# FFN pass of a hybrid decoder layer: kept halo columns, spread norm stages, gating on GpSimd, and a block ahead of each down projection

## The edit

- `hal`, two SBUF buffers of 2 columns for each of the 44 halves: in quarters 0 to 2 ScalarE copies the last two columns of each half into it behind `tap`, and signals `f_c0` with that copy. In quarters 1 to 3 the narrow matmuls are gone, and L1666 and L1670 read `hal`. In quarter 0 the narrow matmuls stay and VectorE copies their result into `hal`. `f_ha`, its copy and its wait are gone.
- `u2tok` is doubled. The norm uses Square, Ln and Exp on ScalarE and one multiply on VectorE. Behind hidden blocks 2 and 12 (`SQ_AT`) two token blocks are squared and scaled together; the transposes follow behind blocks 3, 4, 13, 14 (`TR_AT`), into one bank of 1024 columns each, and the copies into `u2T`, one for each token block, behind blocks 4, 5, 14, 15 (`EV_AT`).
- In quarters 1 to 3 the gate is done by GpSimd.
- `F_STEPS`: block 0 of the next quarter stands ahead of each down projection, on TensorE, ScalarE and VectorE. `f_last` carries the two-block wait of `tap` over the quarter's end.

```diff
-    u2tok = sb("u2tok", [128, D], BF16)
+    u2tok = [sb("u2tok%d" % i, [128, D], BF16) for i in range(2)]
+    hal = [sb("hal%d" % i, [128, 88]) for i in range(2)]
...
-    NORM_AT = {2: 0, 7: 1, 12: 2, 17: 3}
+    SQ_AT = {2: (0, 1), 12: (2, 3)}
+    TR_AT = {3: 0, 4: 1, 13: 2, 14: 3}
+    EV_AT = {fc + 1: c for fc, c in TR_AT.items()}
...
+    def f_last(qi, fc):
+        n = qi * NFC + fc - 2
+        return f_ac(n // NFC, n % NFC) if n >= 0 else None
+    F_STEPS = [("fc", qi, fc) for qi in range(NQ) for fc in range(NFC)]
+    for qi in range(NQ):
+        F_STEPS.insert(F_STEPS.index(("fc", qi + 1, 0)) + 1 if qi + 1 < NQ else len(F_STEPS), ("dn", qi, 0))
...
             for gv in range(2):
                 wo = gv * 128
-                bh = ringB.take(q, ("hh", qi, fc, gv), (f_cv, (qi, fc, gv)))
+                if qi == 0:
+                    bh = ringB.take(q, ("hh", fc, gv), (f_hc, (fc, gv)))
+                    for dk in range(8):
+                        ins = e.matmul(bh[:, 510:512], wu[fc][:, dk, wo:wo + 128], u[:, dk, 0:2], start=(dk == 0), stop=(dk == 7))
+                    p_hh.done(ins, (fc, gv))
                 bm = ringB.take(q, ("up", qi, fc, gv), (f_cv, (qi, fc, gv)))
-                for dk in range(8):
-                    ins = e.matmul(bh[:, 510:512], wu[fc][:, dk, wo:wo + 128], u[:, dk, 0:2], start=(dk == 0), stop=(dk == 7))
-                p_hh.done(ins, (qi, fc, gv))
...
+        def square(*cis):
+            for ci in cis:
+                h, ld = h_of("n", ci)
+                q.wait_ge(*ld)
+                if ci >= 2:
+                    q.wait_ge(*p_fx[ci - 2])
+                f_sq.done(e.activation(out=u2tok[ci % 2][:, :], in_=h[:, :], func=AF.Square, accum_out=st2[ci % 2][:, 0:1]), ci)
+            for ci in cis:
+                s = st2[ci % 2]
+                ins = e.activation(out=s[:, 2:3], in_=s[:, 0:1], func=AF.Ln, scale=1.0 / D, bias=kc[:, EPS:EPS + 1])
+                f_ln.done(ins._wait_ge(*f_sq[ci]), ci)
+            for ci in cis:
+                s = st2[ci % 2]
+                f_rs.done(e.activation(out=s[:, 1:2], in_=s[:, 2:3], func=AF.Exp, scale=-0.5)._wait_ge(*f_ln[ci]), ci)
...
+                ins = e.activation(out=cA2[s][:, :], in_=m[:, :], func=AF.Identity, bias=cb[:, col:col + 1], scale=cw[:, 3 * col:3 * col + 1])
+                ins._wait_ge(*p_up[qi, fc, gv])
+                if qi + 1 < NQ:
+                    ins = e.activation(out=hal[(qi + 1) % 2][:, 2 * col:2 * col + 2], in_=m[:, 510:512], func=AF.Copy)
+                f_c0.done(ins, (qi, fc, gv))
...
-                m, h = ringB["up", qi, fc, gv], ringB["hh", qi, fc, gv]
+                m, h = ringB["up", qi, fc, gv], hal[qi % 2][:, 2 * col:2 * col + 2]
+                if qi == 0:
+                    f_hc.done(e.tensor_copy(out=h, in_=ringB["hh", fc, gv][:, 510:512])._wait_ge(*p_hh[fc, gv]), (fc, gv))
...
-                ins = e.scalar_tensor_tensor(out=b[:, 0:1], in0=h[:, 511:512], scalar=w1, in1=a[:, 0:1], op0=ALU.mult, op1=ALU.add)
+                f_c1h.done(e.scalar_tensor_tensor(out=b[:, 0:1], in0=h[:, 1:2], scalar=w1, in1=a[:, 0:1], op0=ALU.mult, op1=ALU.add), (qi, fc, gv))
...
-                ins = e.scalar_tensor_tensor(out=a[:, 0:2], in0=h[:, 510:512], scalar=w2, in1=b[:, 0:2], op0=ALU.mult, op1=ALU.add)
+                ins = e.scalar_tensor_tensor(out=a[:, 0:2], in0=h, scalar=w2, in1=b[:, 0:2], op0=ALU.mult, op1=ALU.add)
...
     def ffn_pool(e, q):
...
+        for qi in range(1, NQ):
+            q.wait_ge(*p_dn[4 * qi, 1])
+            for fc in range(NFC):
+                s = 2 * ((qi * NFC + fc) % 2)
+                q.wait_ge(*f_cv[qi, fc, 1])
+                f_ap.done(e.tensor_tensor(out=actT[:, fc, :], in0=cB2[s][:, :], in1=cA2[s + 1][:, :], op=ALU.mult)._wait_ge(*f_si[qi, fc]), (qi, fc))
```

More of the change, by code:

```diff
@@ L1613, in norm @@
                 q.wait_ge(*p_up[(ci - 1) // 4 - 2, NFC - 1, 1])
-            for hlf in range(2):
-                ins = e.activation(out=u2T[k][:, hlf * 4:(hlf + 1) * 4, cols],
-                                   in_=ringT["fx", ci, hlf][:, 0:512].rearrange("p (k t) -> p k t", k=4)[:, :, src], func=AF.Copy)
-                f_uT.done(ins._wait_ge(*p_fx[ci, hlf]), (ci, hlf))
+            ins = e.activation(out=u2T[k][:, :, cols], in_=ringT["fx", ci][:, :].rearrange("p (k t) -> p k t", k=8)[:, :, src], func=AF.Copy)
@@ L1630, in silu @@
         def silu(qi, fc):
-            s = 2 * (fc % 2)
+            s = 2 * ((qi * NFC + fc) % 2)
             f_si.done(e.activation(out=cB2[s][:, :], in_=cA2[s][:, :], func=AF.Silu)._wait_ge(*f_cv[qi, fc, 0]), (qi, fc))
         q.wait_ge(*ld_cf["end"])
-        for ci in range(5):
-            norm(ci)
-        for qi in range(NQ):
-            for fc in range(NFC + 1):
-                if fc < NFC:
-                    tap(qi, fc)
-                if fc > 0:
-                    silu(qi, fc - 1)
-                if fc in NORM_AT and qi + 1 < NQ:
-                    norm(5 + 4 * qi + NORM_AT[fc])
+        for ci in range(6):
+            if ci < 5:
+                square(ci)
+            if ci > 0:
+                evac(ci - 1)
@@ L1645, in ffn_act @@
+        for kind, qi, fc in F_STEPS:
+            if kind == "fc":
+                tap(qi, fc)
+                if block_before(qi, fc):
+                    silu(*block_before(qi, fc))
+                if qi + 1 < NQ and fc in SQ_AT:
+                    square(*(5 + 4 * qi + c for c in SQ_AT[fc]))
+                if qi + 1 < NQ and fc in EV_AT:
+                    evac(5 + 4 * qi + EV_AT[fc])
+            elif qi == NQ - 1:
+                silu(qi, NFC - 1)
         pass_end(e, q, "act", 2)
```

105 lines of the change are left out of this document (48 added, 57 removed).

## What the kernel has to compute

```python
u = rms_norm(h, norm2_w[layer])
h = h + conv_ffn(u, w_up[layer], conv_w[layer], conv_b[layer], w_down[layer])

def conv_ffn(u, w_up, conv_w, conv_b, w_down):
    hid = u @ w_up
    hid = (hid * conv_w[0] + shift_right(hid, 1) * conv_w[1]
           + shift_right(hid, 2) * conv_w[2] + conv_b)
    gate, val = jnp.split(hid, 2, axis=-1)
    return (jax.nn.silu(gate) * val) @ w_down
```

## The kernel as it stood

| what | value |
|---|---|
| time, median of 3 runs | 3169.31 us (3166.23 to 3211.84) |
| profiled execution | 3168.08 us |
| its span, slowest core (7) | 3166.5 us, the cores 3149.3 to 3166.5 |
| mean granted clock of TensorE, core 7 | 0.812 |
| busy over the span | PE 2215.6, DVE 1710.1, ACT 1728.7, POOL 632.8 us |
| load of a token block (`hb<-hmid`, x33) | median 3.3 us from issue to landing |
| one-element Ln (L717) and Exp (L719) on ScalarE | 294 and 203 ns |
| table loads in the FFN pass | 13 at L1610, 13 at L1632, 1283 ns each |

### One profiled run, no edit

How to read it: one execution, slowest core, us unless ns; L and a number is a source line. 1 busy time by engine, 2 the same in 40 slices (tenths; PEclk the granted TensorE clock), 3 DMA queues, 4 the chain that set the end, 5 groups by cost and what they waited for, 6 DMA issues and landing times.

```text
span 3166.5 us, 87741 instructions; the slowest of 8 cores (3149.3 to 3166.5 us)
## 1 busy us (share of the span) xinstructions
PE 2215.6 (70%) x36740; PEld 1348.1 (43%) x36740; DVE 1710.1 (54%) x2899; ACT 1728.7 (55%) x3341; POOL 632.8 (20%) x1100
## 2 busy tenths in 40 slices
...
DMA packets 57025, 119.46 MB, mean 38 GB/s; under 512 B 7008, under 2 KB 30560, under 8 KB 56640
## 3 DMA queue, kind: packets, MB, share of 16 engines
...
## 4 chain that ended last, share of the span: by engine, by line
PE 44%; ACT 21%; DVE 21%; issue 9%; DMA 3%; DVEq 0%; SPq 0%; ACTq 0%; POOL 0%; POOLq 0%
PE pb L499 10%; PE pcq L532 6%; PE pcq L1582 4%; PE pcq L1574 3%; PE pcq L1222 2%; PE pb L1231 2%; ACT utok L716 2%; DVE TT L937 2%; PE pb L1182 2%; PE pb L1574 2%; DVE NL L926 2%; DVE cB L1665 1%; DVE hd L1665 1%; PE pbf L550 1%; DVE At L910 1%
## 5 line engine op out<-in xcount | busy, mean ns | idle before, releaser
L499 PE MATMUL pb<-uT,w_in_bf 128*128 128x256 bf16 (+2 forms) x1872 | 354.3, 349 | 45.4 <-ACT lwbuf L727 31.7
L499 PEld LDWEIGHTS pb<-uT,w_in_bf 128*128 128x128 bf16 x1872 | 187.2, 107 | 194.2 <-issue 95.9
L736 ACT ACTIVATE tmp<-pb,pc 128x256 f32<-128x256 f32 (+2 forms) x234 | 131.9, 567 | 248.0 <-PE pb L499 246.5
L937 DVE TENSOR_TENSOR TT<-pcq,TT 128x512 bf16<-128x512 f32 x325 | 209.8, 683 | 99.4 <-PE pcq L532 98.5
L532 PE MATMUL pcq<-NL 64*64 64x64 bf16 x9360 | 224.3, 207 | 41.9 <-DVE S L965 21.3
L532 PEld LDWEIGHTS pcq<-NL 64*64 64x64 bf16 x9360 | 200.2, 122 | 104.9 <-issue 99.6
L1574 PE MATMUL pcq<-u2T,wu 128*128 128x512 bf16 x928 | 232.3, 394 | 0.0
L1032 POOL COPY carry<-tmp 128x1 f32<-128x1 f32 x234 | 43.4, 186 | 842.5 <-ACT tmp L736 842.0
L532 PE MATMUL pcq<-TT,NL 64*64 64x64 bf16 x5200 | 151.9, 207 | 85.0 <-ACT NL L789 45.1
L789 ACT ACTIVATE NL<-pcq 128x512 bf16<-128x512 f32 x325 | 190.2, 597 | 9.0 <-PE pcq L532 8.1
L532 PEld LDWEIGHTS pcq<-TT,NL 64*64 64x64 bf16 x5200 | 128.1, 121 | 120.3 <-issue 108.1
...
## 6 DMA issues: line engine op xcount, KB each, us to landing
...
wu<-w_up POOLq DMA_DIRECT2D x176, 64.0 KB, 8.2
...
```

Of the source, the lines that this page charges most:

```text
L499: ins = e.matmul(b[:, 0:W], w_in[:, dk, cc * 128:(cc + 1) * 128], uT[:, dk, 0:W], start=(dk == 0), stop=(dk == 7))
L736: ins = e.activation(out=tmp[z % 2][:, 1:W + 1], in_=ringP["pj", t, cc][:, 0:W], func=AF.Copy, scale=pc[:, MU + cc:MU + cc + 1])
L937: ins = e.tensor_tensor(out=TT[x][n][:, :, :], in0=two(ringC["T", ch, lev]), in1=TT[x][o][:, :, :], op=ALU.add)
```

## On the chip

New time over old: 0.9585, so faster.

| | before | after |
|---|---|---|
| median of four executions of each | 3170.4 us | 3039.7 us (3032.8 to 3118.2) |
| ratio of the times | | 0.9585, 95% interval 0.9558 to 0.9611 |
| profiled execution, its span | 3168.1, 3166.5 us | 3032.8, 3031.3 us (core 2; the cores 3003.7 to 3031.3) |
| FFN pass in it | 756.0 us | 626.0 us |

The change is 130.7 us faster; 3037 was forecast. The FFN pass lost 130.0 us in the profiled executions, where 131.8 were forecast.

What follows compares the result with a forecast made beforehand. VectorE was taken to set the 5.19 us block, with two convolution halves, the gate and 0.97 us of waiting. The profiled 3168.1 less 131.8 saved plus 1.2 gave 3037 us, range 3005 to 3080.

Steps and rivals of the forecast that it cites:

- The blocked narrow instruction: Quarters 1 to 3: VectorE's two-SBUF-input instruction waits for GpSimd's product, losing 0.58 us a block; period 4.11 us.
- The first quarter: FFN pass, first quarter: 23 blocks of 5.41 us, filling, cold start and two pairs make 136.6 us, 10.1 less.
- ScalarE's waits: Sign for quarters 1 to 3: ScalarE without waits behind a gate; VectorE's 0.97 us of waiting vanish.
- The norms ahead of the first quarter: Five norms before the first quarter: a table load of 1.28 us less, transposed copy 0.5 more, 0.8 us less.
- The pairs of quarters 1 and 2: Two token blocks normalised together in quarters 1 and 2: 3.7 us a pair, lower bound 2.6, upper 6.0.
- Quarter ends and down projections: Quarters 1 to 3: first half and tap 2.6 us, last gate and TensorE's start 1.5; down projections about 40.
- The table loads: Sign at the norms: seven instead of thirteen loads of the norm's table.
- The sum: Whole kernel: 10.1 + 0.8 + 46.6 + 47.4 + 26.9 = 131.8 us less, giving 3037 us.
- No blocking: Rival, 20%: in quarters 1 to 3 narrow operands are not blocked; period 3.53 us, kernel 3015 us.
- Less clock: Rival, 9%: TensorE's dense stretches get only 0.86 of the clock, 3062 us; at 13/16 it would be 3081.
- Bubbles: Rival, 16%: pairs at 6.0 us, silu late at each gate, the load late; +30 us, 3067 us.
- GpSimd as the loop: Rival, 2%: period in quarters 1 to 3 is 2.84 us plus the gate's duration; with 5 us, 3273 us.

Runs made afterwards that it cites:

- e7: Changed kernel, with VectorE in quarters 1 to 3 doing both wide first products, both narrow ones, then the second products: 3008.8 us.
- e4: Changed kernel, with GpSimd making each product of quarters 1 to 3 twice, the first into a buffer nobody reads: 3077.6 us.
- e6: Changed kernel, with a quarter's four token blocks normalised one at a time and not in pairs: ratio 0.9591 to the kernel before.
- e1: Changed kernel, with the gates of all quarters done by VectorE and none by GpSimd: 3112.1 us.
- e2: Changed kernel, with narrow matmuls in every quarter and VectorE reading the halo columns from PSUM, without kept columns: 3029.2 us.
- e3: Changed kernel, with narrow instruction L1702 rewritten as a tensor_scalar whose only tensor input is the kept column: 3018.8 us.

## Afterwards

### Why the prediction was right, and where it was off

The mechanism held, two opposite errors of size nearly cancelled, and one of the signs named did not come.

- *The blocked narrow instruction.* Forecast: period 4.11 us, L1702 near 0.77 in the first half and 0.21 in the second and in the first quarter. Measured: 4.17, 0.85 and 0.21. The term mis-sized is the start of the product, 0.22 behind the convolution's and not 0.18, so that it ends at T + 1.49 and not 1.45. Some blocks take 4.4 to 4.5, the first of a quarter among them (L1702 at 1.08). Over 21 blocks that is 88.7 us in the last quarter for the 86.3 of the sum, and with the last gate the three stretches were 2.4, 2.6 and 2.6 us longer than forecast.
- *The first quarter.* Forecast 136.6 us, measured 130.9. Three terms were too high. The period is 5.33, not 5.41 (1.8 us over 23 blocks): the pitch of VectorE's copy is 0.07 us, not 0.13, and ScalarE's copy adds 0.06, not 0.09. A pair costs about 2.5 us, not 3.3 (1.6 us): the squares start 1.0 us behind the start of a convolution and not 1.5 (2458.71 against 2457.69), and the first multiply starts 5.1 us behind it (2462.83) and not 6.1. And filling with the cold start took 3.3 us, not 5.6.
- *ScalarE's waits.* The sign was "ScalarE without waits behind a gate". But `tap` waits for GpSimd's product in nearly every block of quarters 1 to 3, 2.08 us in the block shown and 98.5 us in all. The prediction's own times have `tap` follow the gate's end directly (at T - 2.66), so its period did not suffer: the loop of product, `tap` and silu needs 3.53 us, and VectorE's 4.17 are longer. The loop shows where VectorE gets faster, in e7, and with a second product in e4.
- *The norms ahead of the first quarter.* Forecast 0.8 us less, measured nothing (37.4 us, before 37.3). ScalarE waits 33.2 us for the loads there; a step that waits for a load can't gain by a shorter list. Among the profiles of the runs this piece went from 37.4 to 41.5 us.
- *The pairs of quarters 1 and 2* at 3.7 us: measured (100.3 - 93.0) / 2 = 3.7. The prediction priced the new stages as a whole. By e6 pairing is worth 3 us in a quarter, and the new form of the stage the rest.
- *Quarter ends and down projections.* Forecast 40 us each, measured 40.3, 40.0, 39.8 and 40.0, and the first convolution behind a down projection 2.7 us behind its end for 2.6. The load of a pair's second block stayed covered.
- *The table loads*: seven in place of thirteen at the norms were forecast, six came.
- *The sum*: 131.8 us forecast, 130.0 measured in the pass. That the median met 3037 within 3 us owes something to chance: the profiled execution was 5.3 us shorter ahead of the pass as well, and the median lies 6.9 us above it.

The rivals. *No blocking* (20%) is out by e1, e2 and e3, and its numbers came nearly true where the blocking was taken away, in e7: period 3.53 us, pairs near 6 us, last quarter 79.0 for its 78.2. That the period is just VectorE's 2 x 1.77 is chance, as another loop sets it there. *Less clock* (9%) is out: 1.00 in the down projection on all eight cores, 0.99 in the densest stretch of e7. *Bubbles* (16%) has a grain of truth, the 0.06 us a block and the late gates behind a pair, at 8 us in all and not 30. *GpSimd as the loop* (2%) is the mechanism itself at its true size: the products took 1.27 us in all 66 cases.
